# Small TensorE matmuls put in order of array tile, and a last key tile cut to its eight rows, in the attention of a decoder layer

## The chip, the core and the metric

The kernel runs on one core of one Trainium2 chip (trn2). The metric is the device time of one execution in microseconds (us), as the median of several runs. A profile of one of these runs is read below; its instruction records carry the line of the kernel that made them.

## The reference: what is computed

One inference step of a hybrid decoder layer, for a prompt of 1024 tokens and for 8 samples of 8 new tokens each, with the same weights. What matters here is the attention branch: three head groups of four heads (head size 64), each with its own window and dilation, all in fp32.

```python
DILATED_GROUPS = ((128, 1), (512, 4), (2048, 16))
# prompt: each query attends to positions t, t-d, ..., t-w
sc = jnp.einsum('bnqrhd,bnkrhd->bnrhqk', qb, kb).astype(jnp.float32) * SCALE
sc = jnp.where(valid[None, :, None, None], sc, NEG_INF)
lse = jax.nn.logsumexp(sc, axis=-1)
p = jnp.exp(sc - lse[..., None]).astype(v.dtype)
o = jnp.einsum('bnrhqk,bnkrhd->bnqrhd', p, vb)
...
# sample: the cached keys and values, and the 8 new ones behind them
k_all = jnp.concatenate([cache_k[g][l].astype(kh.dtype), kh[:, :, hsl]], axis=1)
v_all = jnp.concatenate([cache_v[g][l].astype(vh.dtype), vh[:, :, hsl]], axis=1)
o, lse = dilated_attn_sample(qh[:, :, hsl], k_all, v_all, win, dil)
```

Around it stand the input projection, a spatial gating branch, the merge of both branches with the output projection, and a mixture of experts (32 experts, two per token).

## The kernel before, in words

Each engine has a program of its own, written out by hand, and they meet in semaphores. The layer runs in stages: the input projection (to about 530 us of the profile), the attention (to about 880 us), the merge and output projection, the router, and the experts (from about 1160 us to the end).

The stage of the attention is a loop over slices `sl` (L1072 for TensorE, the same loop on the other engines). In each slice TensorE does one step of each of several chains and then one unit of the input projection's gate columns (`gate_mm`, L914: 24 matmuls of 128x128 weights on 384 or 320 columns, in fp32r, lines 801 to 803), so that the other engines have time to answer. The chains are:

- Prompt attention, one unit per slice, slices 0 to 23 (three groups of eight query tiles). `scores` (L923) adds a mask to two PSUM banks by a bf16 matmul with the identity (L933) and then q times k for four heads (L948). A head has 64 rows, so the heads sit in pairs on rows 0 to 63 (b = 0) and rows 64 to 127 (b = 1) of the array, and their scores go to bank 6 (b = 0) and bank 7 (b = 1). `nb` is 1 or 2 key tiles of 128 keys; in the third group a query tile is two residues of 64 queries each, and output columns 0 to 63 and 64 to 127 of the array are used too. Then come `p_transposes` (L951, L957) and `pv` (L960, L973).
- Sample attention, one unit per slice, from slice 26 on (about 721 us of the profile): 24 units, n = 8 g + b for group g and sample b. `k_transposes` (L980, L989) turns the cached keys; `s_scores` (L992) writes a mask (L1004) and then the scores of four heads (L1010). Two pairs of heads (hp = 0, 1) take columns 0 to 63 and 64 to 127 of the array. Each has a wide matmul over the cached keys (128, 512 or 256 keys in groups 0, 1, 2, since `SKT = [1, 4, 2]` key tiles) and a narrow one over the 8 new keys. `s_tail` (L1014, L1023, L1025) turns the probabilities, and `s_pv` (L1027, L1036) multiplies them by the values: for each key tile i and each of four heads hd one matmul of 32 columns of weights (the head's queries, padded to 32) on 64 columns, into partitions 32 hd to 32 hd + 31 of bank 3. Head hd has its own quarter of the array's columns.

The 8 new values of a sample are the last key tile (index 4) of `vc`, and the probabilities for them are tile 4 of `PTs`. Only rows 0 to 7 of these two are ever written; the matmul of L1036 runs over all 128 rows of them. So GpSimd clears them first, in slice 24: five memsets (L2171), and after them a memset of `qpad` (L2172), which signals the semaphore `zeroed`. VectorE waits for `zeroed` before it fills `qpad` (`pad_queries`, L1725, L1729), and SyncE's queue waits for it (L662) before it issues the first three loads of sample values.

An fp32 matmul in this kernel (L948, L973, L1010, L1036) gives two weight loads and two matmul records, one after the other in the program; a transpose, an fp32r or a bf16 matmul gives one of each.

Of the kernel before, what the change touches and what calls it, by code (L numbers as in the profile page):

```python
# [28 lines left out]
P = 128  # L29
D = 1024  # L30
KT = D // P
NPROMPT, NB, NS, PAST = 1024, 8, 8, 512
# [5 lines left out]
HD, NH = 64, 4  # L38
# [22 lines left out]
SKT = [1, 4, 2]  # L61
# [92 lines left out]
def _build(nc, ctx, a, o):  # L154
# [31 lines left out]
    parts = []  # L186
# [49 lines left out]
    qT = l3.take(6, NPROMPT)  # L236
    kT = l3.take(6, NPROMPT)
# [15 lines left out]
    qpad = ls.take(6 * NB, 2, 32)  # L253
    kc = [ls.take(4, GW) for _ in range(2)]
    vc = [ls.take(5, GW) for _ in range(3)]
    KTs = [ls.take(2, 512) for _ in range(2)]
    PTs = [ls.take(5, P) for _ in range(2)]
# [107 lines left out]
    ps = ctx.enter_context(nc.psum_tensor("ps", [P, 8, 512], F32))  # L365
# [14 lines left out]
    def s(name):  # L380
        if name not in S:
            S[name] = sem(name)
        return S[name]
# [115 lines left out]
    def qcols(x, g, j, which):  # L499

        dil = DIL[g][1]
        if g == 0:
            i = j + which
            return x[:, P * i:P * i + P]
        if g == 1:
            r, n = j // 2, j % 2 + which
            return x[:, P * dil * n + r:P * dil * (n + 1):dil]
        raise AssertionError
# [29 lines left out]
    def _(sp):  # L538
# [116 lines left out]
        for sl in range(S_END):  # L655
            if sl < NG * NTILE:
                load_values(sl)
            if sl == NG * NTILE:
                sp.wait_ge(s("attn_s"), NG * NTILE)
                for i in range(2):  # L660
                    load_cache("k", i, kc[i])
                sp.wait_ge(s("zeroed"), 1)  # L662
                for i in range(3):
                    load_sample_values(i)
            m = sl - S_SAMPLE
            if 0 <= m < NSU:
                if m + 2 < NSU:
                    sp.wait_ge(s("sk_tr"), m + 1)
                    load_cache("k", m + 2, kc[m % 2])
                if m >= 3:  # L670
                    load_sample_values(m)
            n = split_at(sl - 1) if sl else None
            if n is not None and n + 1 < NWIN + 5:
                load_w(n + 1)
                if n + 1 < NWIN:
                    copy_cache(n + 1)
            if sl in (NGU - 4, NGU - 2, NGU):
                load_a((sl - NGU + 4) // 2)
            if sl == NGU + 1:
                for j in range(3):  # L680
                    sp.wait_ge(s(f"sg_st{j}"), 16 * 8)
                sp.wait_ge(s("sattn_s"), NSU)
                load_gate_a(0)
                load_gate_a(1)
                for j in range(4):
                    sp.wait_ge(s(f"attn_st{j}"), 16 * attn_n[-1][j])
                sp.wait_ge(s("attn_o"), NG * NTILE)
            if sl == NGU + 2:
                load_combined(0)
                load_combined(1)  # L690
            if sl == NGU + 4:
                sp.wait_ge(s("sattn_pv"), NSU)
                load_gate_a(2)
                load_gate_a(3)
            for step, i in comb_step(sl):
                if step == 3 and i + 2 < TILES:
                    if i + 2 == TILES - 1:
                        sp.wait_ge(s("sattn_stored"), 16 * sattn_stores)
                    load_combined(i + 2)
            if sl == S_B - 2:  # L700
                sp.wait_ge(s("sattn_stored"), 16 * sattn_stores)
                for j in range(3):
                    sp.wait_ge(s(f"sg_st{j}"), 16 * 16)
            if S_B - 2 <= sl < S_B + 6:
                load_gate_b(sl - S_B + 2)
            if sl == NGU + 15:
                sp.wait_ge(s("w_split"), WO)
                load_wout(0)
            if sl == NGU + 18:
                sp.wait_ge(s("a_mm"), 18)  # L710
                load_wout(1)
                load_wout(2)
# [58 lines left out]
        for t in range(TILES):  # L771
            w = NSAMP if t == ST else P
# [13 lines left out]
    def _(pe):  # L786
        mm, tr = nc.tensor.matmul, nc.tensor.transpose
# [135 lines left out]
        def scores(n):  # L923
            g, j = divmod(n, NTILE)
            nb = nblk(n)
            if n >= 1:
                pe.wait_ge(s("attn_exp"), n)
            else:
                pe.wait_ge(s("qk_T"), 2 * NG * TILES)
            sc = ps[:, 6:8, 0:2 * nb * P].rearrange("p b (h k) -> p b h k", k=nb * P)  # L930
            mask = cbf[:, BPAIR:BPAIR + P] if g == 2 else cbf[:, BPO + (2 - nb) * P:BPO + 2 * P]
            for b in range(2):
                mm(ps[:, 6 + b, 0:2 * nb * P].rearrange("p (h k) -> p h k", k=nb * P), identb,  # L933
                   mask.unsqueeze(1).to_broadcast([P, 2, nb * P]), start=True, stop=True)
            for i in range(2):
                pr = 2 * g + i
                for part in range(2 if g == 2 else nb):
                    for b in range(2):
                        q = qT[64 * b:64 * b + 64, pr, :]
                        k = kT[64 * b:64 * b + 64, pr, :]  # L940
                        if g == 2:
                            r = 2 * j + part
                            half = slice(64 * part, 64 * part + 64)
                            out, qa, ka = sc[half, b, i, half], q[:, r:NPROMPT:16], k[:, r:NPROMPT:16]
                        else:
                            out = sc[:, b, i, part * P:part * P + P]
                            qa, ka = qcols(q, g, j, 0), qcols(k, g, j, part - nb + 1)
                        last = mm(out, qa, ka, start=False, stop=True, skip_group_check=True)  # L948
            last.then_inc(s("attn_s"), 1)

        def p_transposes(n):  # L951
# [40 lines left out]
        def s_scores(n):  # L992
            g, b = divmod(n, NB)
            pe.wait_ge(s("sk_T"), n + 1)
            if n >= 1:
                pe.wait_ge(s("sattn_exp"), n)
            else:
                pe.wait_ge(s("qpad_ready"), 2)
                pe.wait_ge(s("attn_exp"), NU)
            nk = P * SKT[g]  # L1000
            parts = [(0, nk, ps[:, 6, 0:nk])]
            parts.append((nk, NS, ps[:, 6 + (nk // 512), nk % 512:nk % 512 + NS]))
            for i, (k0, w, out) in enumerate(parts):
                mm(out, identb, cbf[:, offs[g] + k0:offs[g] + k0 + w], start=(i == 0 or nk == 512), stop=True,  # L1004
                   skip_group_check=True)
            for i, (k0, w, out) in enumerate(parts):
                for hp in range(2):
                    q = qpad[:, NB * (2 * g + hp) + b, :, :].rearrange("p a b -> p (a b)")
                    rhs = KTs[n % 2][:, hp, 0:nk] if i == 0 else kTs[:, 2 * g + hp, NS * b:NS * b + NS]
                    last = mm(out[64 * hp:64 * hp + 64, :], q, rhs, start=False, stop=True,  # L1010
                              skip_group_check=True)
            last.then_inc(s("sattn_s"), 1)
# [14 lines left out]
        def s_pv(n):  # L1027
            g, b = divmod(n, NB)
            pe.wait_ge(s("sattn_pt"), n + 1)
            pe.wait_ge(s(f"vc_in{n % 3}"), cache_count(n, 3, 1))  # L1030
            if n >= 1:
                pe.wait_ge(s("sattn_o"), n)
            tiles = list(range(SKT[g])) + [4]
            for i in tiles:
                for hd in range(NH):
                    last = mm(ps[32 * hd:32 * hd + 32, 3, P:P + HD], PTs[n % 2][:, i, 32 * hd:32 * hd + 32],  # L1036
                              vc[n % 3][:, i, HD * hd:HD * hd + HD], start=(i == 0), stop=(i == 4), skip_group_check=True)
            last.then_inc(s("sattn_pv"), 1)

        def b_transposes(i):  # L1040
# [1053 lines left out]
    def _(pool):  # L2094
# [68 lines left out]
        for sl in range(S_END):  # L2163
            if 1 <= sl <= NGU:
                store_gate(sl - 1)
            if 3 <= sl < NG * NTILE + 3:
                store_attention(sl - 3)
            if sl == NG * NTILE:
                pool.wait_ge(s("attn_s"), NG * NTILE)
                for last_keys in [x[:, 4, :] for x in vc + PTs]:  # L2170
                    nc.gpsimd.memset(last_keys, 0.0)  # L2171
                nc.gpsimd.memset(qpad, 0.0).then_inc(s("zeroed"), 1)  # L2172
            for g in range(NG):
                if sl == S_SAMPLE + NB * (g + 1) + 2:
                    store_sample_attention(g)
            if S_B + 1 < sl <= S_B + 9:
                add_b(sl - 2 - S_B)
# [84 lines left out]
```

## Time and profile before

| what | value |
|---|---|
| median of 3 runs | 1786.78 us (1785.18 to 1786.94) |
| the profiled execution | 1786.94 us, span of its instructions 1784.9 us |
| mean granted TensorE clock | 0.972 |
| busy: PE, PEld, DVE, ACT, POOL | 94%, 85%, 57%, 43%, 17% of the span |

PE are TensorE's matmuls, PEld its weight loads, DVE is VectorE, ACT ScalarE, POOL GpSimd, SPq the queue of SyncE that issues transfers. A matmul record runs from its start to the end of its results, so the records of matmuls that follow each other overlap; "x8" behind a row of the timeline is a run of eight records of one line, from the first start to the last end. "128*32" is the part of the array that an instruction takes, rows times columns.

### The profile page before, as it was taken

The page shows a single profiled execution, that of the slowest core. Times are in us where ns is not written, and L with a number is a line of the kernel's source. Part 1 is how long each engine was busy: PE and PEld are TensorE (multiplying, and loading weights), DVE is VectorE, ACT ScalarE, POOL GpSimd, SP SyncE. Part 2 cuts the span into 40 slices and gives each one's busy share as a digit, 9 for nine tenths or more (in the row PEclk, how much of TensorE's full clock was granted, in tenths as well). Part 3 has the DMA queues.
Part 4 walks back from the last instruction along what each step waited for, and adds up shares of the span by engine and source line. Part 5 has one row for each costly group of instructions (what it writes and reads, how often), then busy time and mean ns, then how long its engine had stood idle before and what let it go on. Part 6 is the DMA issues. An engine that isn't in the chain of part 4 may idle for free.

```text
span 1784.9 us, 27983 instructions
## 1 busy us (share of the span) xinstructions
PE 1675.9 (94%) x11032; PEld 1511.6 (85%) x11032; DVE 1011.5 (57%) x1427; ACT 775.2 (43%) x1038; POOL 311.2 (17%) x346
## 2 busy tenths in 40 slices
PE   6999999999999999999999899699999999999980
PEld 5999988899988999989999788578888888888860
DVE  5113411167763333223564433589999899898965
ACT  6222211133333233233311122277777778787850
POOL 0000300000010112211011400013233333232310
PEclk9999999999999999999999999699999999999995
DMA  6322523212132223465843312689999999999958
GB/s 191 122 75 87 177 77 124 81 56 95 56 138 102 91 88 96 125 203 174 291 143 115 110 71 71 241 289 378 376 382 374 374 377 401 390 391 380 389 194 300
DMA packets 123930, 365.69 MB, mean 205 GB/s; under 512 B 20129, under 2 KB 80097, under 8 KB 97618
## 3 DMA queue, kind: packets, MB, share of 16 engines
q1 hardware_dynamic: 103250, 312.77, 48.3%
q0 software_dynamic: 19344, 46.99, 7.2%
q10 hardware_dynamic: 1232, 4.46, 0.6%
q8 instruction: 77, 1.26, 0.3%
q14 instruction: 27, 0.22, 0.0%
HBM read 330.41 MB, written 68.52 MB: 224 GB/s over the span
## 4 chain that ended last, share of the span: by engine, by line
PE 89%; DVE 5%; DMA 3%; ACT 1%; issue 1%; POOL 0%; SPq 0%; DVEq 0%; POOLq 0%; ACTq 0%
PE ps L801 15%; PE ps L803 15%; PE ps L802 15%; PE ps L1197 6%; PE ps L1199 6%; PE ps L1198 6%; PE ps L1220 3%; PE ps L1222 3%; PE ps L1221 3%; PE ps L973 2%; PE ps L948 2%; PE ps L1186 2%; DVE part L2024 1%; DMA out_y_prompt<-part 1%; PE ps L874 1%; PE ps L957 1%
## 5 line engine op out<-in xcount | busy, mean ns | idle before, releaser
L801 PE MATMUL ps<-part,part 128*128 128x256 f32 (+3 forms) x1912 | 608.9, 318 | 12.3 <-DVE part L1817 8.5
L803 PE MATMUL ps<-part,part 128*128 128x256 f32 (+3 forms) x1912 | 594.3, 311 | 0.0
L802 PE MATMUL ps<-part,part 128*128 128x256 f32 (+3 forms) x1912 | 594.1, 311 | 0.0
L2024 DVE TENSOR_TENSOR part<-part,part 128x2048 fp32r<-128x2048 f32 x192 | 438.8, 2292 | 58.5 <-ACT part L1490 54.2
L1490 ACT ACTIVATE part<-part 128x2048 fp32r<-128x2048 f32 x192 | 368.2, 1919 | 122.5 <-PE ps L1199 88.6
L801 PEld LDWEIGHTS ps<-part,part 128*128 128x128 f32 x1912 | 366.5, 192 | 21.4 <-DVE part L1817 10.4
L802 PEld LDWEIGHTS ps<-part,part 128*128 128x128 f32 x1912 | 366.9, 192 | 4.6
L803 PEld LDWEIGHTS ps<-part,part 128*128 128x128 f32 x1912 | 366.1, 191 | 5.2
L1197 PE MATMUL ps<-part,part 128*128 128x512 f32 x512 | 204.6, 400 | 5.1 <-DVE part L2030 4.0
L1199 PE MATMUL ps<-part,part 128*128 128x512 f32 x512 | 201.1, 393 | 0.0
L1198 PE MATMUL ps<-part,part 128*128 128x512 f32 x512 | 200.9, 392 | 0.0
L1572 DVE TENSOR_TENSOR part<-part,part 128x2048 fp32r<-128x2048 f32 x34 | 77.9, 2292 | 128.5 <-ACT part L1283 128.4
L1197 PEld LDWEIGHTS ps<-part,part 128*128 128x128 f32 x512 | 97.4, 190 | 26.5 <-DVE part L2030 4.6
L1199 PEld LDWEIGHTS ps<-part,part 128*128 128x128 f32 x512 | 96.9, 189 | 20.9
L1198 PEld LDWEIGHTS ps<-part,part 128*128 128x128 f32 x512 | 97.0, 190 | 19.0
L1220 PE MATMUL ps<-part,part 128*128 128x512 f32 x256 | 102.6, 401 | 1.9 <-DVE part L2038 1.9
L1222 PE MATMUL ps<-part,part 128*128 128x512 f32 x256 | 100.2, 391 | 0.0
L1221 PE MATMUL ps<-part,part 128*128 128x512 f32 x256 | 100.0, 391 | 0.0
L2199 POOL DMA_INDIRECT part<-xn_scratch,idxc x29 | 79.9, 2754 | 25.2 <-POOL idxc L2196 25.2
L1703 DVE TENSOR_REDUCE stat<-ps 128x4 f32<-128x512 f32 (+1 forms) x24 | 22.5, 936 | 106.7 <-PE ps L948 106.6
L1354 ACT ACTIVATE part<-ps 128x384 f32<-128x384 f32 (+1 forms) x48 | 22.7, 473 | 137.2 <-PE ps L803 137.2
L1614 DVE TENSOR_TENSOR part<-ps,part 128x384 f32<-128x384 f32 (+1 forms) x24 | 12.9, 536 | 117.6 <-PE ps L874 86.1
(238 smaller groups left out, 1930.5 us busy)
## 6 DMA issues: line engine op xcount, KB each, us to landing
part<-w_gate SPq DMA_DIRECT2D x64, 1024.0 KB, 7.8
part<-w_up SPq DMA_DIRECT2D x64, 1024.0 KB, 7.2
part<-w_down SPq DMA_DIRECT2D x64, 1024.0 KB, 7.1
part<-w_in SPq DMA_DIRECT2D x25, 1024.0 KB, 5.5
part<-x_prompt SPq DMA_DIRECT2D x16, 512.0 KB, 3.6
part<-expert_out_scratch SPq DMA_DIRECT2D x8, 1024.0 KB, 6.8
gate_scratch<-part POOLq DMA_DIRECT2D x32, 192.0 KB, 3.1
part<-gate_scratch SPq DMA_DIRECT2D x4, 1088.0 KB, 7.5
```

Of the source, the lines that this page charges most:

```text
L801: mm(out, lhs[0](k), rhs[0](k), start=(k == 0), stop=False)
L802: mm(out, lhs[0](k), rhs[1](k), start=False, stop=False)
L803: last = mm(out, lhs[1](k), rhs[0](k), start=False, stop=(k == n - 1))
L1197: mm(bank(2 + j % 2), xgh[:, kk, :], hi[:, k, :], start=(kk == 0), stop=False)
L1198: mm(bank(2 + j % 2), xgh[:, kk, :], lo[:, k, :], start=False, stop=False)
L1199: last = mm(bank(2 + j % 2), xgl[:, kk, :], hi[:, k, :], start=False, stop=(kk == KT - 1))
L1220: mm(bank(5 + half), hTh[:, kk, :], hi[:, k, cols], start=(kk == 0), stop=False)
L1221: mm(bank(5 + half), hTh[:, kk, :], lo[:, k, cols], start=False, stop=False)
L1222: last = mm(bank(5 + half), hTl[:, kk, :], hi[:, k, cols], start=False, stop=(kk == 3))
L1490: act_(ehi[:, off % NSPL, :], eraw[:, off % NRAW, :], ACT.Copy).then_inc(s("e_hi"), 1)
L2024: tt(elo[:, off % NSPL, :], eraw[:, off % NRAW, :], ehi[:, off % NSPL, :].bitcast(F32), ALU.subtract)\
L2199: pool.indirect_dma_start(xg, None, xn_d, bass.IndirectOffsetOnAxis(ap=idxc[:, 0:1], axis=0), bounds_check=T - 1, oob_is_err=False).then_i ...
```

## The change

Three edits.

1. `scores` and `s_scores`: the loops are turned so that all matmuls of one part of the array come one after the other in the program (all of b = 0, then all of b = 1; all of hp = 0, then all of hp = 1). The matmuls themselves are the same.
2. `s_pv`: the loop over heads is the outer one, the loop over key tiles the inner one, and the last key tile is read on its 8 written rows only, 8x32 weights on 8x64, where it was 128x32 on 128x64.
3. The rows that edit 2 no longer reads need no clearing: the five memsets go, and with them SyncE's wait for `zeroed`. The memset of `qpad` stays, with its signal to VectorE.

```diff
@@ SyncE, slice 24
                     load_cache("k", i, kc[i])
-                sp.wait_ge(s("zeroed"), 1)
                 for i in range(3):
                     load_sample_values(i)
@@ scores
-            for i in range(2):
-                pr = 2 * g + i
-                for part in range(2 if g == 2 else nb):
-                    for b in range(2):
-                        q = qT[64 * b:64 * b + 64, pr, :]
-                        k = kT[64 * b:64 * b + 64, pr, :]
...
+            for b in range(2):
+                for i in range(2):
+                    pr = 2 * g + i
+                    q = qT[64 * b:64 * b + 64, pr, :]
+                    k = kT[64 * b:64 * b + 64, pr, :]
+                    out = sc[:, b, i, :]
+                    if g == 2:
+                        for half in range(2):
+                            r = 2 * j + half
+                            rows = slice(64 * half, 64 * half + 64)
+                            last = mm(out[rows, 64 * half:64 * half + 64], q[:, r:NPROMPT:16], k[:, r:NPROMPT:16],
+                                      start=False, stop=True, skip_group_check=True)
+                    else:
+                        qa = qcols(q, g, j, 0)
+                        for kb in range(nb):
+                            last = mm(out[:, kb * P:kb * P + P], qa, qcols(k, g, j, kb - nb + 1), start=False,
+                                      stop=True, skip_group_check=True)
@@ s_scores
-            for i, (k0, w, out) in enumerate(parts):
-                for hp in range(2):
-                    q = qpad[:, NB * (2 * g + hp) + b, :, :].rearrange("p a b -> p (a b)")
+            for hp in range(2):
+                q = qpad[:, NB * (2 * g + hp) + b, :, :].rearrange("p a b -> p (a b)")
+                for i, (k0, w, out) in enumerate(parts):
@@ s_pv
-            tiles = list(range(SKT[g])) + [4]
-            for i in tiles:
-                for hd in range(NH):
-                    last = mm(ps[32 * hd:32 * hd + 32, 3, P:P + HD], PTs[n % 2][:, i, 32 * hd:32 * hd + 32],
-                              vc[n % 3][:, i, HD * hd:HD * hd + HD], start=(i == 0), stop=(i == 4), skip_group_check=True)
+            for hd in range(NH):
+                out = ps[32 * hd:32 * hd + 32, 3, P:P + HD]
+                for i in range(SKT[g]):
+                    mm(out, PTs[n % 2][:, i, 32 * hd:32 * hd + 32], vc[n % 3][:, i, HD * hd:HD * hd + HD],
+                       start=(i == 0), stop=False)
+                last = mm(out, PTs[n % 2][0:NS, 4, 32 * hd:32 * hd + 32], vc[n % 3][0:NS, 4, HD * hd:HD * hd + HD],
+                          start=False, stop=True)
             last.then_inc(s("sattn_pv"), 1)
@@ GpSimd, slice 24
                 pool.wait_ge(s("attn_s"), NG * NTILE)
-                for last_keys in [x[:, 4, :] for x in vc + PTs]:
-                    nc.gpsimd.memset(last_keys, 0.0)
                 nc.gpsimd.memset(qpad, 0.0).then_inc(s("zeroed"), 1)
```

## Rows read from the trace of the kernel before

**Rows 1.** The page: engines, granted TensorE clock in 40 slices, chain that ended last.

```profile
PE 1675.9 (94%) x11032; PEld 1511.6 (85%) x11032; DVE 1011.5 (57%) x1427; ACT 775.2 (43%) x1038; POOL 311.2 (17%) x346
...
PEclk9999999999999999999999999699999999999995
...
PE 89%; DVE 5%; DMA 3%; ACT 1%; issue 1%; POOL 0%; SPq 0%; DVEq 0%; POOLq 0%; ACTq 0%
```

**Rows 2.** Sample attention: length, busy us PE, PEld, DVE, ACT, POOL, clock, DMA share, GB/s.

```profile
720.00:885.00 165.00, 165.00 (x1724) 151.59 (x1723) 58.43 (x160) 57.88 (x105) 23.10 (x41) 1.00 0.62 197
```

**Rows 3.** TensorE by line and form: count, busy us, mean ns of one.

```profile
L948 PE MATMUL ps<-part,part 64*128 64x128 f32 x216 | 24.0, 366 | 0.0
L1036 PE MATMUL ps<-part,part 128*32 128x64 f32 x640 | 13.9, 223 | 0.0
```

**Rows 4.** Timeline, a slice of group 0: start us, length us, engine, instructions.

```profile
735.99 0.51 PE L1010 MATMUL ps<-part,part 128*64 128x128 f32 x8
...
736.42 0.43 PE L1036 MATMUL ps<-part,part 128*32 128x64 f32 x16
736.78 0.14 PEld L1023 LDWEIGHTS ps<-cst,part 128*128 128x128 f32 x1
```

**Rows 5.** The same cut to 736.40-736.45, and group 1's to 806.27-806.29.

```profile
736.42 0.26 PE L1036 MATMUL ps<-part,part 128*32 128x64 f32 x4
```

```profile
806.27 0.65 PE L1010 MATMUL ps<-part,part 128*64 128x512 f32 x2
```

**Rows 6.** Timeline, a slice of group 1 and one of group 2.

```profile
806.27 1.15 PE L1010 MATMUL ps<-part,part 128*64 128x512 f32 x8
...
807.35 0.77 PE L1036 MATMUL ps<-part,part 128*32 128x64 f32 x40
808.05 0.42 PEld L1023 LDWEIGHTS ps<-cst,part 128*128 128x128 f32 x4
```

```profile
847.55 0.54 PE L1036 MATMUL ps<-part,part 128*32 128x64 f32 x24
848.02 0.20 PEld L1023 LDWEIGHTS ps<-cst,part 128*128 128x128 f32 x2
```

**Rows 7.** Timeline of the spatial gating, where the row count changes from block to block.

```profile
306.62 0.69 PE L872 MATMUL ps<-part,cst 1*128 1x256 f32 x2
307.25 0.52 PEld L874 LDWEIGHTS ps<-part,part 128*128 128x128 f32 x4 [0.33 <-issue]
307.25 0.71 PE L874 MATMUL ps<-part,part 128*128 128x128 f32 x4
307.89 0.29 PEld L878 LDWEIGHTS ps<-part,cst 1*128 1x128 f32 x2
307.89 0.43 PE L878 MATMUL ps<-part,cst 1*128 1x64 f32 x2
308.25 0.29 PEld L880 LDWEIGHTS ps<-part,part 64*128 64x128 f32 x2
```

```profile
301.57 0.94 PE L874 MATMUL ps<-part,part 128*128 128x128 f32 x6
```

**Rows 8.** Timeline, `scores` with two key tiles, with one, and in the third group.

```profile
605.41 2.25 PE L948 MATMUL ps<-part,part 64*128 64x128 f32 x16
```

```profile
614.38 1.30 PE L948 MATMUL ps<-part,part 64*128 64x128 f32 x8
```

```profile
702.93 0.79 PE L948 MATMUL ps<-part,part 64*64 64x64 f32 x16
```

**Rows 9.** Timeline of GpSimd and of SyncE's queue in slice 24.

```profile
712.25 1.54 SPq L609 DMA_DIRECT2D part<-cache_k_w  x2
...
717.05 1.12 POOL L2171 MEMSET part<- 128x256 f32 x5
718.08 2.69 POOL L2172 MEMSET part<- 128x3072 f32 x1
...
720.80 0.33 SPq L609 DMA_DIRECT2D part<-cache_v_w  x1
```

More of the change, by code:

```diff
@@ L934, in scores @@
                    mask.unsqueeze(1).to_broadcast([P, 2, nb * P]), start=True, stop=True)
-            for i in range(2):
-                pr = 2 * g + i
-                for part in range(2 if g == 2 else nb):
-                    for b in range(2):
-                        q = qT[64 * b:64 * b + 64, pr, :]
-                        k = kT[64 * b:64 * b + 64, pr, :]
[L941 to L948, printed above, removed]
+            for b in range(2):
[15 more added lines that the diff above has]
+                                      stop=True, skip_group_check=True)
             last.then_inc(s("attn_s"), 1)
```

## The prediction

> **What bounds the kernel now.** I read the page first. TensorE is busy 94% of the span and the chain that ended last runs 89% through it [rows 1]. Then the table by stretch, for the stage that holds two of the three edited functions: in the 165.00 us from 720 to 885 TensorE is busy 165.00 us, VectorE 58 and ScalarE 58, at a granted clock of 1.00 [rows 2]. TensorE never waits there, so each microsecond that it works more or less in that stretch is one of the kernel's time, and one saved on another engine is worth nothing. The groups by form show how much work the edited lines are: L1036 has 640 records that each last 223 ns, but the line is busy only 13.9 us, and L948's large form 216 records and 24.0 us [rows 3]. 640 times 223 ns would be 143 us: the records of L1036 lie over each other about ten deep, four array tiles side by side and several records in flight in each. Last I read the timeline closely, for what lets them.
>
> **How the order is now turned into overlap.** The program puts both records of head 0 first, then both of head 1. Four records of L1036 start in the first hundredths of a unit, and all four have ended 0.26 us after the first start, when the mean record alone takes 0.22 [rows 3, 5]. Two records of one tile can't both do that, since the weights of the second have to replace the first's; so these are the first records of the four heads. TensorE looks past instructions that wait for their tile and starts later ones of a free tile. The same holds for the wide matmuls of L1010: two 512-column records end after 0.65 us [rows 5], and all eight records after 1.15 us [rows 6], when four wide ones at 0.43 us of streaming each (128 columns of fp32 stream in 0.11 us, below) would take 1.7 us alone.
> The look-ahead is at least six instructions: to reach head 3's first record, L1036 must pass the second load and matmul of heads 0, 1 and 2.
> From the block with 4 records per tile to that with 10, the length from first load to the next block's first load goes from 0.36 us (736.42 to 736.78 [rows 4]) to 0.70 (807.35 to 808.05 [rows 6]); with 6 it is 0.47 [rows 6]. So a record of 64 columns costs its tile 0.056 us, and four tiles pay it together.
>
> **What happens where the array is divided in another way.** Where the rows or columns that an instruction takes change, the next block's weight load starts 0.07 us before the recorded end of the last matmul, never earlier: 736.78 against 736.42 + 0.43, 808.05 against 807.35 + 0.77, 307.25 against 306.62 + 0.69, 307.89 against 307.25 + 0.71, 308.25 against 307.89 + 0.43 [rows 4, 6, 7]. Nothing of the next block runs beside the old one. The three of these from L872 to L880 change only the rows (1, 128, 1, 64, columns 128 throughout), so a change of rows alone is enough.
> [...]
>
> **The change part by part.**
> *s_pv.* Edit 2 makes each of the 24 units a sequence of eight blocks: head 0's cached tiles on 128x32, head 0's last tile on 8x32, head 1's cached tiles, and so on. Every boundary changes the rows, so no two heads can overlap. The price of a block of n records in one tile: the 4-tile block with n = 4 takes 0.36 us, of which about 0.02 is that the four tiles start one after another (an estimate: 0.26 above against 0.22 and a weight load that nothing hides yet), so 0.34 + 0.056 (n - 4): 0.23 us for n = 2, 0.34 for n = 4, 0.565 for n = 8. Cutting the rows from 128 to 8 doesn't shorten a record: L872's and L880's, with 1 and 64 rows and 64 columns of data, are no shorter than this (0.43 us for two with a 128-column load [rows 7] has the load as its larger part).
> - Group 0 (one cached tile, n = 2): 4 x (0.23 + 0.23) = 1.84 us, now 0.36: +1.48, eight times: +11.8.
> - Group 1 (four, n = 8): 4 x (0.565 + 0.23) = 3.18, now 0.70: +2.48: +19.8.
> - Group 2 (two, n = 4): 4 x (0.34 + 0.23) = 2.28, now 0.47: +1.81: +14.5.
> Together +46.1 us. All of it lies on TensorE's path [rows 2]; no idle time there can take it up.
> The trace has no 8x32 block. Its upper bound is the two-record block with 128-column loads, 0.36 us (307.89 to 308.25 [rows 7]): 96 blocks at 0.13 more give +12.5, so +58.6. I take 0.23, since the loads are of 32 columns as in the block of [rows 4]. The lower bound is that a boundary costs nothing but the tiles still go one after another: 4 x (2 SKT + 2) x 0.056 is 0.90, 2.24 and 1.34 us against the 0.22, 0.56 and 0.34 that the tiles stream now, +26.9 us in all.
>
> *scores.* Same matmuls, same boundaries, other order. Two records, one of each row half, take (2.25 - 1.30) / 4 = 0.24 us between them [rows 8], so 0.12 each: the halves run side by side but no faster than one after the other. L874's records of the same size, alone on the full array, take (0.94 - 0.71) / 2 = 0.115 each [rows 7]. If the look-ahead still reaches the other half (now 14 instructions away instead of two) nothing changes: 0. If it doesn't, 16 records take about 0.38 + 15 x 0.115 = 2.1 us instead of 2.25 and 8 take 1.2 instead of 1.30: at most -0.2 in 11 units and -0.1 in 5, and as little in the 8 units of the third group (0.79 us [rows 8]), some -3 us. The bound on the other side, that a half alone keeps 0.24 us per record, would be +0.12 x 216 = +26 us; L874's 0.115 with the load hidden excludes it. I take 0, since both ends are near it.
>
> *s_scores.* Between the wide records of the two column halves now stand one load and matmul of the same half, after the change three (the second wide one, two narrow ones): six instructions, the distance that L1036 already passes. I take 0. If the halves went one after another, each unit would pay two wide records more, 2 x 0.11, 2 x 0.43 and 2 x 0.21 us in the groups, with the narrow ones eight times some 0.1: about +13 us.
>
> *Memsets and the wait.* The five memsets are 1.12 us of GpSimd, and SyncE's queue stands from 713.8 (712.25 + 1.54) to 720.80 for `zeroed` [rows 9]. Without the wait the three loads of sample values go out 7 us sooner; behind it in the queue stand the loads of keys. The first of these values is read at 736.42 [rows 4], 15 us later than they are issued now, and TensorE doesn't wait in between [rows 2]. `qpad` is ready 1.1 us sooner, also hidden. 0, and without that cover at most 7 us once.
>
> **Sum.** 1786.9 (the profiled execution, span 1784.9 and 2.0 around it, and within 0.2 of the median of 1786.8) + 46.1 = 1833.0 us.
>
> **Rivals.**
> 1. The 8-row matmul counts as the same division (its column quarter is unchanged) and TensorE runs ahead over the heads. Then each tile has as many records as now, s_pv stays at 0.36, 0.70 and 0.47 us, and with up to -3 from scores the time is 1784 to 1787: not slower. This decides only if the boundary is free and the look-ahead spans a head (20 instructions in group 1); with one of them missing it is +27 or more. Against it: the row-only boundaries of [rows 7]. 8%, half of it faster.
> 2. Boundaries free, tiles one after another: +27, 1814. The same rows speak against it. 5%.
> 3. The look-ahead ends short, so that the column halves of s_scores go one after another: 1833 + 13 - 3 = 1843. For it: the trace shows six instructions at the closest and no more. 15%. The page "TensorE: Matmul & The Clock Gate" of the Trainium skill, section "Step-by-step: what each phase is for", has the matmuls in program order with only weight loads pulled ahead, which gives this 1843 as well; as a strict rule it doesn't fit the four records that are over after 0.26 us [rows 5].
> 4. The clock. With longer stretches of small matmuls the grant could fall to 1.2 GHz in this stage. It was 1.00 throughout here [rows 2], beside a fall to a mean of 0.6 in one slice of the page [rows 1]. Each microsecond of the 165 so spent would double: 1870 and far beyond. 3%.
>
> The forecast has the remaining 69%.
>
> **Numbers.** 1833. Forecast and rival 3 together are 84%; their sizes are uncertain by the block's upper bound (+12) and scores' -3. From 1813 (rival 2, -1) to 1850 the range holds these and rival 2, less some 8% for a block near its bound combined with rival 3. A measurement of this kernel tells about 0.2% (3.6 us) from no change. Faster: half of rival 1, 4%. Same: the rest of it and a little more, 5%. Slower: 91%.
>
> **What would show it.** In the profile after: L1036 still 640 records, half of group 0's with 8 rows; blocks of two 8-row records 0.23 us apart from the next load; a unit from its first load to L1023's 1.84, 3.18 and 2.28 us; L1036 busy some 60 us instead of 13.9; L948 and L1010 as now within 3 us; the stretch of the sample attention 211 us long at clock 1.00, TensorE still without a wait in it; L2171 gone and SyncE's loads at 714. Wrong would be: heads that overlap across the 8-row blocks, a boundary much dearer or cheaper than the 0.07 us rule, or L1010's wide records no longer in pairs.

## The result and the profile after

| | before | after |
|---|---|---|
| median | 1785.98 us (1782.84 to 1786.94, 4 runs) | 1851.85 us (1851.51 to 1852.21, 4 runs) |
| ratio | | 1.0364, 95% interval 1.0343 to 1.0385 |
| profiled execution, span | 1786.94, 1784.9 us | 1851.12, 1849.2 us |
| mean granted TensorE clock | 0.972 | 0.967 |

The change costs 65.9 us, where 46 were forecast. Four more executions of the changed kernel, the profiled one among them, took 1844.13 to 1852.07 us; the median and the interval above are of the other four. The page shows the same chain as before, through TensorE, now 91% of the span (89% in [rows 1]). VectorE and ScalarE do the same work. TensorE is busy 65 us longer with the same matmuls (eight records of 11032 are missing from this trace), and the clock row has two slices at 8, the 12th (508 to 555 us) and the 15th (647 to 693), that were at 9:

```profile
PE 1741.3 (94%) x11024; PEld 1562.1 (84%) x11032; DVE 1011.6 (55%) x1427; ACT 775.5 (42%) x1038; POOL 310.9 (17%) x341
...
PEclk9999999999989989999999999979999999999995
...
PE 91%; DVE 4%; DMA 2%; ACT 1%; issue 1%; POOL 0%; SPq 0%; DVEq 0%; POOLq 0%; ACTq 0%
```

The table by stretch says in which stage the time is (columns as in [rows 2]: start and end, length, busy us of PE, PEld, DVE, ACT and POOL, clock, DMA share, GB/s). A *unit* is one query tile of the prompt attention, or one sample and group of the sample attention; a *two-tile unit* of `scores` has two key tiles and 16 records, a *one-tile unit* 8. Prompt attention (from the first mask of `scores`) and sample attention (from the first mask of `s_scores`) of the kernel before:

```profile
534.60:725.40 190.80, 186.74 (x1417) 172.20 (x1417) 67.86 (x126) 61.41 (x223) 33.50 (x61) 0.99 0.30 96
725.40:882.00 156.60, 156.60 (x1672) 143.22 (x1671) 55.52 (x151) 56.79 (x102) 18.29 (x33) 1.00 0.62 195
```

and of the kernel after:

```profile
534.90:745.20 210.30, 206.22 (x1417) 191.66 (x1417) 67.81 (x126) 61.54 (x223) 32.57 (x56) 0.94 0.27 87
745.20:947.50 202.30, 201.88 (x1664) 173.72 (x1671) 55.88 (x152) 56.68 (x102) 18.36 (x33) 1.00 0.48 154
```

The sample attention grew by 45.7 us at clock 1.00: that is the stage and the size that were forecast. The prompt attention grew by 19.5 us, where nothing was forecast, and its clock fell from 0.99 to 0.94.

**s_pv.** A unit of group 0 in the timeline after, matmuls:

```profile
755.80 0.51 PE L1012 MATMUL ps<-part,part 128*64 128x128 f32 x8
756.25 0.30 PE L1038 MATMUL ps<-part,part 128*32 128x64 f32 x2
756.48 0.29 PE L1040 MATMUL ps<-part,part 8*32 8x64 f32 x2
756.70 0.30 PE L1038 MATMUL ps<-part,part 128*32 128x64 f32 x2
...
757.84 0.29 PE L1040 MATMUL ps<-part,part 8*32 8x64 f32 x2
758.06 0.33 PE L1025 MATMUL ps<-cst,part 128*128 128x128 f32 x1
```

Eight blocks, each 0.22 to 0.23 us after the one before, 1.81 us from 756.25 to 758.06 where [rows 4] had 0.36 us. In the weight loads of the same unit, each block's load starts 0.07 to 0.08 us before the recorded end of the matmuls ahead of it (756.47 against 756.25 + 0.30, 756.70 against 756.48 + 0.29):

```profile
756.47 0.13 PEld L1040 LDWEIGHTS ps<-part,part 8*32 8x32 f32 x2
756.70 0.14 PEld L1038 LDWEIGHTS ps<-part,part 128*32 128x32 f32 x2
```

In group 1 a block of eight records takes 0.56 us (836.03 to 836.59) and a block of two with 8 rows 0.23 (to 836.82); the unit ends 3.15 us after its start, at 839.18:

```profile
836.03 0.63 PE L1038 MATMUL ps<-part,part 128*32 128x64 f32 x8
836.59 0.29 PE L1040 MATMUL ps<-part,part 8*32 8x64 f32 x2
836.82 0.63 PE L1038 MATMUL ps<-part,part 128*32 128x64 f32 x8
...
839.18 0.66 PE L1025 MATMUL ps<-cst,part 128*128 128x128 f32 x4
```

All 24 units from first load to the next block's first load: 1.81, 3.15 and 2.26 us in the three groups, 57.8 us in all, where before it was 12.2 (8 times 0.36, 0.70 and 0.47): +45.6.

**scores.** A two-tile unit of group 1, first its records that start within 1.12 us, then those within 0.02 us more, then all:

```profile
611.21 1.30 PE L949 MATMUL ps<-part,part 64*128 64x128 f32 x4
```

```profile
611.21 1.73 PE L949 MATMUL ps<-part,part 64*128 64x128 f32 x6
```

```profile
611.21 3.37 PE L949 MATMUL ps<-part,part 64*128 64x128 f32 x16
```

For 1.13 us only four records start, all of the first row half. At 612.34 two start at once: the fifth of the first half, and the first of the second half. So the second half starts when three records of the first one, six instructions, still stand between. (That these records belong to the first half follows from the order of the program; the profile doesn't name the half.) Before, both halves started at once: their first two records start within 0.05 us, as the cut to 605.40-605.45 of the kernel before shows:

```profile
605.41 0.60 PE L948 MATMUL ps<-part,part 64*128 64x128 f32 x2
```

The whole took 2.25 us [rows 8] and takes 3.37 now.

The third group shows that this is not a distance counted over all instructions. There the second row half also stands 14 instructions behind, but the first half's eight records are shared by two column halves, four each. Four records start within 0.04 us of each other, as the cut to 722.70-722.80 shows, and the unit is no longer than before:

```profile
722.76 0.40 PE L944 MATMUL ps<-part,part 64*64 64x64 f32 x4
```

They are read as the first ones of the four parts, since the next four start 0.14 us later and more. The first record of the second row half has then passed three records of each column half, twelve instructions. What these traces bear out is a reach per part: three more records of one part may wait without holding up the next part, a fourth holds it up.

Over all 24 units, from first load to the next block's first load: group 0's two-tile units 1.09 to 1.64 us (the first of them, at the lower clock, 2.01 to 3.02), group 1's two-tile units 2.17 to 3.30, its one-tile units within 0.01 and the third group's within 0.05 of before; 32.6 to 41.4 us in all, +8.8.

**The clock.** The rest of the prompt attention's 19.5 us is TensorE's clock. In the records, stretches of 6.8 us at 1.2 GHz begin at 632, 653 and 673 us, where before the grant was 2.4 GHz throughout, and the stretch that begins at 540 is 6.8 us instead of 3.4. Timeline after, around the first of the three:

```profile
628.44 3.37 PE L949 MATMUL ps<-part,part 64*128 64x128 f32 x16
631.74 0.71 PE L959 MATMUL ps<-cst,part 128*128 128x128 f32 x4
632.24 3.52 PE L975 MATMUL ps<-part,part 128*128 128x64 f32 x16
635.52 0.61 PE L800 MATMUL ps<-part,part 128*128 128x320 f32 x1
635.94 0.47 PE L801 MATMUL ps<-part,part 128*128 128x320 f32 x1
...
639.24 0.31 PE L802 MATMUL ps<-part,part 128*128 128x320 f32 x1
```

The fall begins 0.5 us behind a two-tile unit of `scores`, as the other two do within 0.6 us of theirs; the gate matmuls of the same shape take 0.47 us in it and 0.31 after it. TensorE had not been idle. What they cost can be read by itself: the stretches from the end of these three two-tile units to the next unit of `scores`, with the same matmuls as before, are 3.2 us longer each (they begin at 631.7, 652.1 and 673.2 us), and the one from 544 us, in the longer fall at 540, is 1.1 us longer: 10.7 us in all, which is what the table's 19.5 - 8.8 leaves. Another 0.5 us of the clock is inside the 8.8, in the first two-tile unit. By the table from 600 to 720, before and after:

```profile
600.00:720.00 120.00, 120.00 (x910) 111.62 (x910) 41.71 (x82) 37.83 (x143) 23.44 (x44) 1.00 0.30 94
```

```profile
600.00:720.00 120.00, 120.00 (x792) 111.91 (x791) 38.65 (x73) 34.91 (x129) 16.74 (x31) 0.91 0.24 76
```

TensorE is busy all 120 us both times and starts 118 matmuls fewer, at 0.91 instead of 1.00.

**What didn't move.** `s_scores`: 17.3 us in all before, 17.5 after. The longest waits of TensorE from 520 to 960 us are at the start of the stage, as before (columns: us in total, times, longest):

```profile
PE ps L932 <- ACT part L1392: 4.1, 1, 4.1
PE ps L903 <- DVE part L1645: 3.5, 2, 2.3
```

SyncE's queue now issues the first load of sample values directly behind the keys, 11.7 us before the sample attention begins at 745.2:

```profile
732.06 1.43 SPq L609 DMA_DIRECT2D part<-cache_k_w  x2
733.53 0.43 SPq L609 DMA_DIRECT2D part<-cache_v_w  x1
```

The ledger: 45.6 (`s_pv`) + 8.8 (`scores`) + 10.7 (clock) + 0.2 (`s_scores`) = 65.3; the span grew by 64.3. What follows the attention took 1.2 us less than before (901.7 against 902.9).

### The profile page after: what moved, and what is told of

It reads as the page before. It is cut to its first block, busy times and chain, and to the rows that moved or that the text cites. A ratio compares the mean times of both kernels' runs of the same rounds, so it can differ in the third digit from the quotient of the medians.

```text
span 1849.2 us, 27970 instructions
## 1 busy us (share of the span) xinstructions
PE 1741.3 (94%) x11024; PEld 1562.1 (84%) x11032; DVE 1011.6 (55%) x1427; ACT 775.5 (42%) x1038; POOL 310.9 (17%) x341
## 4 chain that ended last, share of the span: by engine, by line
PE 91%; DVE 4%; DMA 2%; ACT 1%; issue 1%; POOL 0%; SPq 0%; DVEq 0%; POOLq 0%; ACTq 0%
PE ps L800 15%; PE ps L801 15%; PE ps L802 15%; PE ps L1201 6%; PE ps L1203 6%; PE ps L1202 6%; PE ps L1226 3%; PE ps L1224 3%; PE ps L1225 3%; PE ps L1038 2%; PE ps L975 2%; PE ps L949 2%; PE ps L1190 1%; DVE part L2028 1%; DMA out_y_prompt<-part 1%; PE ps L1040 1%
## 5 line engine op out<-in xcount | busy, mean ns | idle before, releaser
L800 PE MATMUL ps<-part,part 128*128 128x256 f32 (+3 forms) x1912 | 610.9, 320 | 11.2 <-DVE part L1821 6.8
L2140 POOL DMA_DIRECT2D gate_scratch<-part x48 | 26.5, 552 | 342.3 <-ACT part L1358 342.3
```

The costliest lines, as they stand in the source:

```text
L800: mm(out, lhs[0](k), rhs[0](k), start=(k == 0), stop=False)
```

## The experiments

Each was timed beside the kernel before on the same chip. The first four share one set of runs of before (median 1785.68 us of 13), the last four another (1786.38 us of 25). "Blocks" are lengths from a block's first load to the next block's first load, in us, and their sum over the 24 units.

**1. The order of `scores` alone.** Only edit 1's half in `scores` (the diff of the change, nothing else).

> Only the order of the matmuls in scores is changed. Theory A (two costs in scores): the blocks of L948 get longer by 8.8 us as in the changed kernel (group 0 with two key tiles 1.09 to 1.64 us, group 1 2.17 to 3.30, group 2 as before), and during group 1 the granted clock falls to half for three stretches of 6.8 us, another 10 us: 1786 + 19 = 1805. Rival B (the fall of the clock is chance and not of this edit): the blocks are longer, but the clock in 534 to 720 us stays at 0.99: 1786 + 9 = 1795. Rival C (the look-ahead works in scores and the longer blocks came from elsewhere): 1786.

Measured: 1805.86 us (1802.70 to 1807.03), ratio 1.0108 (1.0090 to 1.0126). The blocks are those of the kernel after (1.64, 3.30, 1.24; sum 41.5), and so are the falls of the clock at 632, 653 and 673 us:

```profile
600.00:720.00 120.00, 120.00 (x793) 111.91 (x792) 38.63 (x73) 34.91 (x129) 16.68 (x31) 0.91 0.23 76
```

The +20 us that the forecast missed belong to this loop alone, blocks and clock together. The mean granted clock of its four executions is 0.964 to 0.966, that of the 13 of before beside it 0.969 to 0.974, so the falls are not of the profiled execution alone. In the kernel after it was 0.964 to 0.970; the 0.970 is that of the shortest execution, 1844.13 us, and which falls are missing there isn't known.

**2. `s_pv` alone.** Edits 2 and 3 whole, `scores` and `s_scores` as before.

> Only s_pv is changed (heads outside, last key tile on 8 rows), with the memsets and SyncE's wait gone. Theory A: a unit from first load to L1023's load takes 1.81, 3.15 and 2.26 us in groups 0, 1, 2, 45.6 us more in all, the clock stays as before, and nothing else moves: 1786 + 46 = 1832. Rival B (the fall of the clock belongs to s_pv or to the sum of the edits): 1832 + 10 = 1842. Rival D (part of the 46 is taken up by waits elsewhere): below 1827.

Measured: 1830.90 us (1829.38 to 1834.48), ratio 1.0253 (1.0234 to 1.0272). Blocks 1.81, 3.15 and 2.26, sum 57.8, as after; clock 1.00 from 600 to 720. The two ratios give +45.2 and +20.2 us by their medians, together 65.4 of the 65.9.

**3. Heads outside, without the 8-row cut.** Which part of the 45.6 us is order and which the boundaries? The last key tile stays on 128 rows and the memsets and the wait stay.

```diff
-            for i in tiles:
-                for hd in range(NH):
+            for hd in range(NH):
+                for i in tiles:
                     last = mm(ps[32 * hd:32 * hd + 32, 3, P:P + HD], ...
```

> s_pv with the heads outside, but the last key tile on all 128 rows, so that no boundary stands inside a unit; memsets and wait stay. It parts the price of the order from that of the boundaries. Theory A (TensorE looks some six instructions past the oldest one that waits): the next head starts when three of a head's records are left, units of about 0.6, 1.9 and 1.0 us for groups 0, 1, 2, where now 0.36, 0.70, 0.47: some +15 us, 1801. Rival E (the look-ahead spans a whole head, only the boundaries cost): 1786. Rival F (no look-ahead between tiles when their records are grouped): units of 1.04, 2.38 and 1.48 us, +27 us: 1813.

Measured: 1797.36 us (1796.79 to 1798.91), ratio 1.0061 (1.0044 to 1.0078). Blocks 0.38, 1.77 and 0.88, sum 24.2, +12.0. Group 1's unit, which took 0.70 us from load to load before:

```profile
820.81 1.84 PE L1036 MATMUL ps<-part,part 128*32 128x64 f32 x40
```

Where a head has ten records, the next one starts when three of them are left: in the cut to 820.80-821.18 eight records start, seven of head 0 and the first of head 1, 0.365 us behind the start.

```profile
820.81 0.61 PE L1036 MATMUL ps<-part,part 128*32 128x64 f32 x8
```

Where a head has four records, all four heads start within 0.04 us (cut to 737.65-737.71), and the unit takes 0.38 us against 0.36:

```profile
737.66 0.28 PE L1036 MATMUL ps<-part,part 128*32 128x64 f32 x4
```

Head 3's first record passes three waiting records of each of the heads 0, 1 and 2 there, 18 instructions. So the expectation of 0.6 us for this group, six instructions past the oldest one that waits, was wrong, and the reach per part of `scores` holds: three waiting records of a part hold nobody up, a fourth does.

The order alone costs 12.0 us of the 45.6, a little less than expected. The other 33.6 come when the 8-row blocks stand between the heads: 7 boundaries inside each unit, 168 in all, 0.20 us each, and most of that is the overlap of the heads that they forbid. Experiment 5 has the 8-row cut without the order at 3.2, so the two prices don't add: 30.4 of the 45.6 us come only with both.

**4. `scores` in fours.** Heads of one row half still alternate, but in runs of both key tiles: of the half that stands first three records wait at most, six instructions, before the other half's.

```diff
-                for part in range(2 if g == 2 else nb):
-                    for b in range(2):
+                for b in range(2):
+                    for part in range(2 if g == 2 else nb):
```

> scores in the order i, b, key tile: with two key tiles four records of one row half come in a row instead of two (before) or eight (the change), so the next record of the other half is six instructions behind. Theory A (look-ahead of six): the blocks stay at 1.09 and 2.17 us, 1786, no change. Rival G (the cost grows with every record that stands between): about a third of the way to the changed kernel, 1.2 and 2.5 us a block, +3 us and perhaps some fall of the clock: 1789 to 1795.

Measured: 1786.87 us (1785.11 to 1789.03), ratio 1.0005 (0.9996 to 1.0015), no difference. Two-tile blocks 1.19 and 2.35 (1.09 and 2.17 before), sum 34.0, +1.4; no fall of the clock. Not quite the 0 expected, and in group 0 the rival's 1.2 us came; its 2.5 in group 1, its +3 us and its fall of the clock didn't. It is a sixth of the 8.8 us that the full turn costs in blocks. The first two records of a unit still start together; the 0.10 and 0.18 us come behind the middle, where the second half's fifth record can start its weight load only when the first half has three records left (605.77 us in the unit that begins at 604.64). That load isn't hidden any more, and the next step is 0.41 us instead of 0.24.

**5. The 8-row cut, tiles outside.** Order as before, so that the four heads' 8-row matmuls stand together at the end and there is one boundary more per unit. The memsets and the wait go, as in the change.

```diff
+            for i in range(SKT[g]):
                 for hd in range(NH):
...
+            for hd in range(NH):
+                last = mm(ps[32 * hd:32 * hd + 32, 3, P:P + HD], PTs[n % 2][0:NS, 4, 32 * hd:32 * hd + 32],
+                          vc[n % 3][0:NS, 4, HD * hd:HD * hd + HD], start=False, stop=True, skip_group_check=True)
```

> s_pv keeps the order of before (key tiles outside, heads inside), and only the last key tile is cut to its 8 rows; the five memsets and SyncE's wait are gone. One boundary stands inside a unit instead of seven. Theory A (a boundary costs the drain and an open weight load, some 0.12 us, and the four heads still run side by side on either side of it): units of 0.49, 0.83 and 0.60 us, 24 times 0.13 = +3 us, 1789. Rival (8-row matmuls are dear in themselves, whatever the order): +8 us or more. Rival (the memsets and the wait were worth something): 1785 or less.

Measured: 1789.20 us (1787.33 to 1790.87), ratio 1.0009 (1.0000 to 1.0019): +2.8 us by the medians, at the edge of what the runs tell from none. Blocks 0.49, 0.83 and 0.60, sum 15.4: +0.13 in each unit, +3.2. A unit of group 0, matmuls:

```profile
740.15 0.32 PE L1034 MATMUL ps<-part,part 128*32 128x64 f32 x8
740.40 0.31 PE L1037 MATMUL ps<-part,part 8*32 8x64 f32 x8
740.65 0.33 PE L1022 MATMUL ps<-cst,part 128*128 128x128 f32 x1
```

The four tiles run side by side on either side of the boundary (eight records in 0.32 and 0.31 us, like one tile's two in the kernel after), but not across it. The page "TensorEngine Tiling (Array Packing)" of the Trainium skill, section "Key Properties", says both things, that tiles work independently and that a change of mode drains the engine; this trace agrees, and puts the second at 0.13 us per unit here.
This run also bounds edit 3: with the memsets and the wait gone, the whole is 2.8 us above before, give or take 1.7, where the blocks cost 3.2.

**6. The turned order in group 0 only.** Its query and key columns lie next to each other; those of group 1 are 4 apart, `x[:, P * dil * n + r:P * dil * (n + 1):dil]`, and of the third group 16.

```diff
+            order = [(i, part, b) for b in range(2) for i in range(2) for part in parts] if g == 0 else \
+                [(i, part, b) for i in range(2) for part in parts for b in range(2)]
```

> The turned order of scores in group 0 alone; groups 1 and 2 as before. Theory A (the falls of the clock come from group 1's blocks of 3.3 us on half of the array): group 0's blocks 1.09 to 1.64, +4.3 us with the first at the lower clock, no fall of the clock in 600 to 720 us, 1786 + 4.3 = 1790, or 1792 with one more stretch at 540 us. Rival H (the clock falls wherever the halves are taken one after the other, in group 0 as well): some +10 us more, 1800.

Measured: 1791.48 us (1788.69 to 1795.17), ratio 1.0030 (1.0020 to 1.0040). Blocks 1.64 in group 0, the rest as before, sum 36.9, +4.3; clock 1.00 from 600 to 720, the stretch that begins at 538 6.8 us long instead of 3.4. The time is 5.1 us above before: the blocks' 4.3 and 1.0 us at the longer stretch at 538. The falls at 632 to 673 don't come without the turned units of group 1.

**7. Contiguous columns, order as before.** ScalarE's copy of the transposed queries and keys sorts them by residue for groups 1 and 2, so that `scores` reads 128 or 64 columns next to each other.

```diff
-            return x[:, P * dil * n + r:P * dil * (n + 1):dil]
+            return x[:, 2 * P * r + P * n:2 * P * r + P * n + P]
...
+                for a in range(2):
+                    dst = full[:, 2 * g + a, :].rearrange("p (r c) -> p r c", r=dil)[:, :, P * n + w:P * n + w + run]
+                    ins.append(act_(dst, src[:, a, :].rearrange("p (q r) -> p r q", r=dil), ACT.Copy))
```

> Order of before, but the queries and keys of groups 1 and 2 lie in SBUF so that the 128 (or 64) tokens of a residue are next to each other; ScalarE's copy after the transposes sorts them. Theory S (fp32 operands read with a step of 4 or 16 elements load and stream at half the rate, which is why group 1's block takes 2.17 us and group 0's 1.09): group 1's blocks fall to 1.09 and 0.62, group 2's from 0.70 to some 0.45, -8.7 us, 1777. Rival T (group 1's blocks are slow for another reason than the step): 1786, or more if ScalarE's sorting copy delays the projection.

Measured: 1775.21 us (1774.42 to 1776.75), ratio 0.9938 (0.9921 to 0.9954), faster than both kernels: 11.2 us below the one before. Group 1's two-tile and one-tile units:

```profile
603.54 1.16 PE L948 MATMUL ps<-part,part 64*128 64x128 f32 x16
...
611.41 0.71 PE L948 MATMUL ps<-part,part 64*128 64x128 f32 x8
```

They took 2.25 and 1.30 us [rows 8]; group 0's, with the same shape, took this 1.16 before (548.04 us of its timeline). Blocks 1.09 and 0.65, the third group's 0.39 instead of 0.70, sum 23.4, -9.2 us; the other 2 us lie outside these blocks, and their cause stays open. Busy us by form, mean ns of one: 17.3, 298 against the 24.0, 366 of [rows 3]:

```profile
L948 PE MATMUL ps<-part,part 64*128 64x128 f32 x216 | 17.3, 298 | 0.0
```

So the distance of the columns set the step: in a two-tile unit the records of one row half start 0.236 us apart with columns 4 elements apart and 0.112 us apart with contiguous ones, about twice the rate, and the third group, 16 apart, gained 0.70 to 0.39. Both operands were sorted together, so which of the two was the slow one isn't shown.

**8. Contiguous columns and the turned order.** Experiment 7 with edit 1's `scores`.

> The sorted layout with the changed kernel's order of scores. With theory S a block of two key tiles takes 1.64 us in group 1 too, where the changed kernel has 3.30: +0.55 us in each of 11 units against the sorted layout alone, +6 us, and no fall of the clock, 1783. Rival H (the clock falls because of the order, whatever the length of the block): 1783 + 10 = 1793.

Measured: 1783.02 us (1781.41 to 1784.96), ratio 0.9982 (0.9973 to 0.9992): 7.8 us above experiment 7. Two-tile units now take the same in both groups:

```profile
608.91 1.71 PE L950 MATMUL ps<-part,part 64*128 64x128 f32 x16
```

Blocks 1.64, 0.65 and 0.41, sum 30.1, +6.7 over experiment 7, and from 600 to 720 us the clock holds:

```profile
600.00:720.00 120.00, 120.00 (x961) 112.06 (x960) 44.47 (x88) 40.15 (x150) 27.05 (x49) 1.00 0.31 100
```

The other 1.1 us of the 7.8 are at the stretch of 1.2 GHz from 538, 6.8 us long here and 3.4 in experiment 7. The same order of instructions with faster operands has no fall in group 1. What the falls came with was the turned unit of 3.3 us on columns 4 apart. Whether its length or its slow operands matter isn't parted.

## Why the prediction was right and where it was wrong

- *TensorE sets the end, each us in the stage is one of the kernel's.* Right: `s_pv`'s blocks grew by 45.6 us and its stage by 45.7, and ledger and span agree within 1.0 us (the ledger's clock term is a remainder, but it agrees with the stretches read by themselves).
- *s_pv, +46.1.* Right: 1.81, 3.15, 2.26 against 1.84, 3.18, 2.28; +45.6, in the full change and alone. The 8x32 block, which the trace before didn't show, takes 0.23 us as taken, and a change of rows alone is a boundary (experiment 5). "L1036 busy some 60 us" was 43.0 + 28.2 = 71.2 in the two lines: the records of neighbouring blocks overlap by 0.07 us, 192 times 0.07 is 13.4, and 57.8 + 13.4 = 71.2. The path has 57.8.
- *s_scores, 0; memsets and wait, 0.* `s_scores` right: blocks 17.5 against 17.3. Rival 3, that its halves go one after another, fell. The memsets and the wait weren't tried apart from the 8-row cut; inside it they show nothing (experiment 5).
- *scores, "I take 0".* This is the step that failed: 19.5 us in the stage, 20.2 alone. The forecast had the bound, "that a half alone keeps 0.24 us per record", at +26 us, and excluded it by L874's 0.115 us. But the unit it was read from [rows 8] is one of group 1, whose columns are 4 apart, and L874's are contiguous: both 128 columns long on 128, and about twice the rate between them. The trace before held the counterexample, group 0's unit of the same sixteen records in 1.16 us. So 2.25 - 1.30 over four pairs, 0.24 us, was the step of one half, and "side by side but no faster than one after the other" was wrong: each half kept its 0.24 us and two ran at once. The turn took half of that overlap: eight steps of a pair became twelve (four of the first half alone, four of both, four of the second alone). The second half now starts four steps late. In group 1 the first step, whose load nothing hides, is 0.42 us and the others 0.236: 0.42 + 3 x 0.236 = 1.13 us more per unit, as measured; in group 0 0.21 + 3 x 0.112 = 0.55, as measured.
- *The look-ahead.* "At least six instructions" was true, but counted the wrong thing. The reach isn't a distance in the program: 12 instructions were passed in the third group and 18 in experiment 3, where no part had more than three records waiting; with seven records of the first half waiting (14 instructions) the other half of a two-tile unit started late. The traces fit three waiting records per part in every unit looked at. That is why the turn cost the two-tile units alone, and why `s_scores`, with three waiting records, moved by 0.2 us. The prediction's sentence on `scores` gave both cases, "if the look-ahead still reaches" and if not, a size near 0, because of the failed step above, so the open reach seemed not to matter. The page "TensorE: Matmul & The Clock Gate" of the Trainium skill, section "Step-by-step: what each phase is for", keeps matmuls in program order and lets only weight loads go ahead. This trace doesn't agree: at 612.34 us a matmul of the second half starts with the fifth of the first, ahead of three that stand before it in the program. The measurement decides.
- *The clock.* Rival 4 had a fall to 1.2 GHz at 3%, in the sample stage. It came in the prompt stage, for which the prediction had no clock term, and cost some 11 us of the total. The sample stage, with its longer stretches of 32-column matmuls, stayed at 1.00. Why it came with the 3.3-us units and not with the 1.6-us ones, and why the first of four such units isn't followed by a fall, stays open.

The direction and the larger term held, and the mechanism of `s_pv` with them. The range ended at 1850, 1.9 us below the result, because `scores` and the clock behind it, +20 us, stood in the sum as 0.

## What to carry to other kernels

Let matmuls on different parts of the array alternate. Here up to four records of one part in a row (two fp32 matmuls) cost 0 to 0.2 us a unit, and with six to ten the other parts started late. A change of the rows between the parts makes them serial: 0.13 us where it stood once behind all four heads, 0.20 us each where it stood between the heads. No wait for another engine shows any of this in the profile. Before one line's step time is set against another's, look at the operands' strides in the code, not only at the shape in the profile: fp32 columns 4 apart took twice the time here, and a copy that sorts them where data is copied anyway was the gain here (-11 us), while cutting 128 rows to 8 saved nothing. When TensorE sets the end, check the granted clock of every stage after a change, those that were thought untouched above all.

## What the runs showed of the hardware beyond the forecast

- A part of the array with up to three waiting records let the next part's instructions pass, 12 of them in the third group and 18 in experiment 3; a fourth waiting record held the next part up (starts 1.13 us late in `scores`, 0.365 us in experiment 3).
- fp32 matmuls of 64x128 on 128 columns, both operands with columns 4 elements apart, start 0.236 us apart on one row half where contiguous ones start 0.112 us apart. The mean duration by form shows it weakly (366 against 298 ns), since it mixes 120 records of group 0, contiguous either way, with 96 of group 1.
- An 8-row matmul is no shorter than a 128-row one: 226 against 224 ns by record, 0.23 us a block of two either way.
- With TensorE never idle (120.00 us busy of 120.00), the granted clock fell three times for 6.8 us to 1.2 GHz, each time within 0.6 us of the end of a `scores` unit of 3.3 us, in both kernels that have such units. In the eight others it stayed at 2.4 GHz from 600 to 720 us.
